# Splitting the norms of a diffusion backbone into context and latent token pairs, and moving the second gates into the output projection

## The chip, the core and the metric

One core of a Trainium2 chip (trn2) runs the whole kernel. The metric is the device time of one execution in microseconds (us). The kernel before has a median of 2002.39 us over 3 runs (2002.33 to 2003.32).

## What is computed

Two layers over 512 tokens of width 1024: 256 context tokens (two tiles of 128, numbers 0 and 1) and 256 latent tokens (tiles 2 and 3). All arithmetic is float32; each large product is made of three products of split operands (high x high, high x low, low x high).

```python
for l in range(2):
    h  = modulate(rmsnorm(x,  norm_mix[l]), mod[0],   mod[1])      # latent tokens
    hc = modulate(rmsnorm(xc, norm_mix[l]), mod_c[0], mod_c[1])    # context tokens
    pl, pc = split_columns(h @ w_in[l]), split_columns(hc @ w_in[l])
    # attention, latent attention and recurrence on pl, pc
    x = x + mod[2] * (concat @ w_out[l])
    h = modulate(rmsnorm(x, norm_ffn[l]), mod[3], mod[4])
    # layer 0 does the same to xc; layer 1 has only the latent tokens here
    y = swiglu(h) if l == 0 else moe_swiglu(h)      # dense, then top 2 of 8 experts
    x = x + mod[5] * y
return rmsnorm(x, norm_final)
```

## The kernel before

`x` holds four token tiles of 128 x 1024. Weights come through SP in slabs of up to 128 x 2048 (1 MB) into a ring of three (`raw`). `Splitter` (L373) makes of each slab a high part on ScalarE (L395) and a low part on VectorE (L398), again in rings of three: slab i can be split once the products of slab i-3 are done, and SP can load slab i once both parts of slab i-3 are made. The engines run lists of instructions in order, written out by hand; semaphores tie them. `split.up_to(i)` in the list of ScalarE or VectorE is the place where it makes the parts that are not made yet, up to slab i.

`project` (L740) makes one 512-column half of a projection: slab by slab, within a slab tile by tile, three products per block of 128 rows. Each tile has its own accumulator bank `acc[t]`. VectorE then multiplies with the gate and adds to `x` (`add_gated`, L2020 and L2021).

A norm stage is a chain over all tiles at once. ScalarE squares and sums each row of `x` (`squares_of_x`, L1275), VectorE makes the mean (L1678), ScalarE loads the table for the root and takes it (L1280), VectorE takes the reciprocal (L1680) and writes the normalised tiles `xn` (L1682). TensorE transposes them into four `tmp` banks (L806, shown as L771), VectorE modulates the even column blocks (L1705) and ScalarE the odd ones (L1294), both into `hf`; ScalarE makes the high part `hT_hi` (L1299), VectorE the low part `hT_lo` (L1714). There are three such stages after the first: behind the output projection of layer 0 (feeding the feed-forward chunks `gu`), behind the feed-forward of layer 0 (feeding the gate products of layer 1, L836), and behind the output projection of layer 1 (feeding the experts). Barriers over three engines (`phase_end`) stand at the ends of the stages.

`gates(i)` spreads a gate vector over all partitions: small products on TensorE (L1081), a copy by ScalarE into `gate_all` (L1473), in four quarters of two banks. The first gates are made before the output projection, the second after it, into the same `gate_all`; the second ones run beside the norm's start.

The feed-forward of layer 0 has 11 `gu` chunks of 256 hidden columns in two groups, and after each group the down projection in two halves (`down`, five and six chunks of hidden rows, three slabs per half). Down halves are made by `project` too.

## Time and profile before

| what | value |
|---|---|
| median of 3 runs | 2002.39 us |
| profiled execution | 1996.17 us, its span 1994.2 us |
| TensorE busy (PE) | 1868.8 us |
| VectorE busy (DVE) | 1256.5 us |
| ScalarE busy (ACT) | 1060.7 us |
| mean granted TensorE clock | 0.97 |

The span runs from the first to the last instruction. All rows are of one execution. The stages around the change lie at 385 to 476 us (output projection, norm and first chunk of layer 0), 797 to 874 us (last down half, norm and gate products) and 1096 to 1132 us (output projection and norm of layer 1). The three products of one block are shown as single instructions of TensorE. The granted clock is 1.00 at 2.4 GHz and 0.50 at 1.2 GHz.

### The profile page before, as it was taken

The page shows a single profiled execution, that of the slowest core. Times are in us where ns is not written, and L with a number is a line of the kernel's source. Part 1 is how long each engine was busy: PE and PEld are TensorE (multiplying, and loading weights), DVE is VectorE, ACT ScalarE, POOL GpSimd, SP SyncE. Part 2 cuts the span into 40 slices and gives each one's busy share as a digit, 9 for nine tenths or more (in the row PEclk, how much of TensorE's full clock was granted, in tenths as well). Part 3 has the DMA queues.
Part 4 walks back from the last instruction along what each step waited for, and adds up shares of the span by engine and source line. Part 5 has one row for each costly group of instructions (what it writes and reads, how often), then busy time and mean ns, then how long its engine had stood idle before and what let it go on. Part 6 is the DMA issues. An engine that isn't in the chain of part 4 may idle for free.

```text
span 1994.2 us, 27438 instructions
## 1 busy us (share of the span) xinstructions
PE 1868.8 (94%) x9302; PEld 1493.1 (75%) x9302; DVE 1256.5 (63%) x1753; ACT 1060.7 (53%) x1487; POOL 97.1 (5%) x148
## 2 busy tenths in 40 slices
PE   5999999889999999798989879999999999999996
PEld 3888855667888888677846758888888888888885
DVE  2645455453323333543564369898989898989896
ACT  3633255432222222442345348787878787878784
POOL 0253000000000000023100000000000000000000
PEclk8999999999999999898999979999999999999999
DMA  8311158212223222221237069999999999999994
GB/s 303 123 57 56 43 192 306 73 64 72 98 84 106 80 101 79 80 98 64 77 125 234 2 221 360 330 362 329 357 333 359 334 360 334 360 332 355 335 358 170
DMA packets 292059, 404.00 MB, mean 203 GB/s; under 512 B 13584, under 2 KB 225680, under 8 KB 291984
## 3 DMA queue, kind: packets, MB, share of 16 engines
q1 hardware_dynamic: 291984, 402.99, 59.7%
q8 instruction: 49, 0.80, 0.2%
q14 instruction: 26, 0.21, 0.0%
HBM read 401.89 MB, written 1.05 MB: 202 GB/s over the span
## 4 chain that ended last, share of the span: by engine, by line
PE 52%; DVE 3%; ACT 2%; issue 1%; DMA 0%; POOL 0%; DVEq 0%; ACTq 0%; PEldq 0%
PE acc L691 36%; PE acc L933 4%; PE tmp L673 1%; PE acc L836 1%; PE tmp L685 1%; PE acc L660 1%; PE tmp L660 1%; PE acc L760 1%; PE acc L1050 1%; PE acc L782 1%; PE tmp L884 1%; PE acc L636 0%; PE tmp L1028 0%; PE acc L771 0%; ACT w_hi L395 0%
## 5 line engine op out<-in xcount | busy, mean ns | idle before, releaser
L1612 DVE TENSOR_TENSOR w_lo<-raw,w_hi 128x1024 fp32r<-128x1024 f32 x528 | 628.2, 1223 | 84.4 <-ACT w_hi L1223 80.3
L1223 ACT ACTIVATE w_hi<-raw 128x1024 fp32r<-128x1024 f32 x528 | 548.1, 1059 | 129.9 <-PE acc L691 51.0
L691 PE MATMUL acc<-w_hi,hg_hi 128*128 128x512 f32 x704 | 282.9, 402 | 6.2 <-DVE w_lo L1612 6.2
L691 PE MATMUL acc<-w_hi,hg_lo 128*128 128x512 f32 x704 | 276.0, 392 | 0.0
L691 PE MATMUL acc<-w_lo,hg_hi 128*128 128x512 f32 x704 | 275.5, 391 | 0.0
L398 DVE TENSOR_TENSOR w_lo<-raw,w_hi 128x2048 fp32r<-128x2048 f32 (+2 forms) x68 | 152.9, 2264 | 167.3 <-ACT w_hi L395 167.0
L395 ACT ACTIVATE w_hi<-raw 128x2048 fp32r<-128x2048 f32 (+2 forms) x68 | 125.5, 1869 | 147.0 <-PE acc L760 123.5
L760 PE MATMUL acc<-w_hi,hT_hi 128*128 128x512 f32 x448 | 176.1, 393 | 8.4 <-PEq L423 5.3
L760 PE MATMUL acc<-w_hi,hT_lo 128*128 128x512 f32 x448 | 174.9, 390 | 0.0
L760 PE MATMUL acc<-w_lo,hT_hi 128*128 128x512 f32 x448 | 174.8, 390 | 0.0
L691 PEld LDWEIGHTS acc<-w_hi,hg_hi 128*128 128x128 f32 x704 | 132.9, 189 | 33.2 <-issue 6.4
L691 PEld LDWEIGHTS acc<-w_hi,hg_lo 128*128 128x128 f32 x704 | 132.7, 189 | 28.3
L691 PEld LDWEIGHTS acc<-w_lo,hg_hi 128*128 128x128 f32 x704 | 133.1, 189 | 25.0
L691 PE MATMUL acc<-w_hi,eT_hi 128*128 128x512 f32 x352 | 139.0, 395 | 0.0
L691 PE MATMUL acc<-w_hi,eT_lo 128*128 128x512 f32 x352 | 137.3, 390 | 0.0
L691 PE MATMUL acc<-w_lo,eT_hi 128*128 128x512 f32 x352 | 137.1, 389 | 0.0
L933 PE MATMUL acc<-w_hi,hT_hi 128*128 128x512 f32 (+3 forms) x304 | 121.1, 398 | 4.5 <-DVE w_lo L398 4.5
L933 PE MATMUL acc<-w_lo,hT_hi 128*128 128x512 f32 (+3 forms) x304 | 116.4, 383 | 0.0
L933 PE MATMUL acc<-w_hi,hT_lo 128*128 128x512 f32 (+3 forms) x304 | 116.3, 382 | 0.0
L760 PEld LDWEIGHTS acc<-w_hi,hT_hi 128*128 128x128 f32 x448 | 84.5, 189 | 26.8 <-PEq L423 5.5
L760 PEld LDWEIGHTS acc<-w_hi,hT_lo 128*128 128x128 f32 x448 | 84.4, 188 | 17.7
L760 PEld LDWEIGHTS acc<-w_lo,hT_hi 128*128 128x128 f32 x448 | 84.5, 189 | 17.1
(286 smaller groups left out, 2805.5 us busy)
## 6 DMA issues: line engine op xcount, KB each, us to landing
raw<-moe_w_gate SPq DMA_DIRECT2D x176, 512.0 KB, 6.0
raw<-moe_w_up SPq DMA_DIRECT2D x176, 512.0 KB, 6.5
raw<-moe_w_down SPq DMA_DIRECT2D x176, 512.0 KB, 5.2
raw<-w_mod SPq DMA_DIRECT2D x96, 512.0 KB, 4.9
raw<-w_in SPq DMA_DIRECT2D x44, 512.0 KB, 4.6
raw<-ffn_w_gate SPq DMA_DIRECT2D x22, 512.0 KB, 3.7
raw<-ffn_w_up SPq DMA_DIRECT2D x22, 512.0 KB, 4.8
raw<-ffn_w_down SPq DMA_DIRECT2D x20, 512.0 KB, 4.8
```

What stands on the lines that cost most here:

```text
L395: nc.scalar.activation(hi, src, ACT.Copy).then_inc(*hi_split.did(i))
L398: nc.vector.tensor_tensor(lo, src, hi.bitcast(F32), ALU.subtract).then_inc(*lo_split.did(i))
L660: mm = nc.tensor.matmul(gather_banks[r][:, o:o + P], part[:, t, k * P:(k + 1) * P], pick_tok[:, t, :], start=(t == 0), stop=(t == 1))
L673: nc.tensor.matmul(scatter_banks[r][:, :], pick_slot[:, t, :], y_sb[:, n * 512:(n + 1) * 512], start=True, stop=True)\
L685: mm = nc.tensor.transpose(tmp[j % 2][:, c * P:(c + 1) * P], e_tok[:, j % 2, c * P:(c + 1) * P], ident)
L691: mm = nc.tensor.matmul(bank[:, :], st[:, k0 + kk, :], e_moving(wt, q, kk, n0), start=(first and kk == 0 and wt is w_hi and st is st_hi), ...
L760: mm = nc.tensor.matmul(acc[t][:, 0:bb - a], st[:, k, t * P:(t + 1) * P], wt[:, kk, a:bb], start=(s == 0 and kk == 0 and st is stat_hi and ...
L782: mm = nc.tensor.matmul(bank[32 * kk:32 * kk + 32, :], cond_act[:, 4 * kh + kk, :], view(raw, i, 4, 512)[:, kk, :], start=(kh == 0), stop= ...
L836: mm = nc.tensor.matmul(acc[g][:, :], wt[:, kk, cols], mv[:, 4 * s + kk, :], start=(s == 0 and kk == 0 and wt is hi and mv is hT_hi), stop ...
L933: mm = nc.tensor.matmul(acc[t][:, 0:bb - a], st[:, 4 * kh + kk, t * P:(t + 1) * P], wt[:, kk, a:bb], start=(kh == 0 and kk == 0 and st is ...
L1223: nc.scalar.activation(e_half(w_hi, q, half), e_half(raw, q, half), ACT.Copy).then_inc(*sig("e_hi").did((q, half)))
L1612: tt(e_half(w_lo, q, half), e_half(raw, q, half), e_half(w_hi, q, half).bitcast(F32), ALU.subtract).then_inc(*sig("e_lo").did((q, half)))
```

## The change

The norm behind the output projection of layer 0, and the one behind its feed-forward, are each made for a pair of tiles at a time: context (0, 1), then latent (2, 3). The product before the norm is made pair by pair, with all its slabs gone through twice (`project_pairs`), and so is the product behind it (the first `gu` chunk; the gate products of layer 1, which then have 256 columns instead of 512). TensorE's list has the transposes of the context pair inside the latent pair's products, and those of the latent pair inside the context pair's products of the next projection. The squares are made in halves of 512 columns. A throw-away root (`preload_root`) stands ahead of the real ones. Each pair is modulated in a buffer of four pieces (`hf_pair`, laid over `act_tok`), in two rounds. The barriers at these two stages are gone.

The second gates are made between the two halves of the output projection, in both layers, into rows of their own; layer 1 makes only the latent tiles' gates, half of the quarters. `gate_all` grows from 2 to 4 rows, `upd` shrinks to one buffer. The norm behind the output projection of layer 1 keeps its form and its barriers.

```diff
+            def project_pairs(key, slab_keys, k_firsts, stat_hi, stat_lo, free_signal, between, stationary=None):
+                for pair, tiles in enumerate(SEGMENTS):
+                    for s, sk in enumerate(slab_keys):
...
+                        pe.wait_ge(*lo_split.at(i))
+                        if stationary:
+                            pe.wait_ge(*stationary(pair, s))
...
+                        if pair and not last_s:
+                            mm.then_inc(*slab_used.did(i))
+                        between(pair, s)
+            def segment_transposes(l, which, sg):
+                pe.wait_ge(*sig("xn_ready").at((l, which, sg)))
+                for b in range(4):
+                    if sg:
+                        pe.wait_ge(*sig("modulated_by_act" if b % 2 else "modulated_by_dve").at((l, which, 0, bank_ks(b)[1])))
...
+                def project_gates_by_segment():
+                    for sg in range(2):
...
+                        for s in range(2):
...
+                            pe.wait_ge(*lo_split.at(i))
+                            pe.wait_ge(*sig("h_lo").at((l, 0, sg, 2 * s + 1)))
...
+                            if (sg, s) == (0, 0):
+                                segment_transposes(l, 0, 1)
...
 # TensorE, behind attention
-                for n in range(2):
-                    project(("out", l, n), [("out", l, n, kh) for kh in range(2)], [0, 4], hT_hi, hT_lo, act_t,
-                pe.wait_ge(*sig("acc_added").at((l, "out", 1, 3)))
+                project(("out", l, 0), [("out", l, 0, kh) for kh in range(2)], [0, 4], hT_hi, hT_lo, act_t,
                 gates(1)
-                pe.wait_ge(*sig("gate_all").at((l, 1, 3)))
-                phase_end(pe, "pe", "out")
-                norm_transposes(1, act_t)
+                if l == 0:
+                    def context_transposes(pair, s):
+                        if (pair, s) == (1, 0):
+                            pe.wait_ge(*sig("gate_all").at((0, 1, 3)))
+                            segment_transposes(0, 1, 0)
...
+                    def latent_transposes(pair, s):
+                        if (pair, s) == (0, 0):
+                            segment_transposes(0, 1, 1)
...
 # ScalarE, layer 0 behind attention
+                    split.up_to(slab_at[("out", l, 1, 0)])
+                    gates(1)
+                    split.up_to(slab_at[("out", l, 1, 1)])
+                    for t in range(TILES):
+                        half_square(0, 1, (0, "out"), 0, t)
+                    preload_root(56)
+                    split.up_to(slab_at[("gu", 0, 0, 0)])
+                    for sg, pair in enumerate(SEGMENTS):
+                        for t in pair:
+                            half_square(0, 1, (0, "out"), 1, t)
+                            if t == 2:
+                                split.up_to(slab_at[("gu", 0, 0, 1)])
+                        segment_root(0, 1, sg)
+                        segment_high(0, 1, sg)
...
 # ScalarE, start of layer 1
+                    for sg, pair in enumerate(SEGMENTS):
+                        for t in pair:
+                            half_square(1, 0, key, 1, t)
+                        segment_root(1, 0, sg)
+                        split.up_to(slab_at[("in", 1, "gates", sg)])
+                        segment_high(1, 0, sg)
...
 # VectorE, layer 0 behind attention
+                    split.up_to(slab_at[("gu", 0, 0, 0)])
+                    for sg, pair in enumerate(SEGMENTS):
+                        for t in pair:
+                            added((l, "out"), 1, t)
+                        segment_normalised(l, 1, sg, lambda: split.up_to(slab_at[("gu", 0, 0, sg)]))
+                        segment_rest(l, 1, sg)
...
 # VectorE, last down half of layer 0
+                            for sg, pair in enumerate(SEGMENTS):
+                                for t in pair:
+                                    added(key, n, t)
+                                segment_normalised(l + 1, 0, sg, lambda: None)
+                                segment_rest(l + 1, 0, sg)
+                                split.up_to(slab_at[("in", l + 1, "gates", sg)])
```

`segment_normalised` makes the mean, runs what it is given as `meanwhile`, waits for the root and writes the two tiles. `segment_rest` and `segment_high` are VectorE's and ScalarE's lists for one pair: modulate two blocks each, high and low parts of two blocks at a time, twice; the second round waits for the low parts of the first.

## Rows read from the trace of the kernel before

**Rows 1.** The page's busy time, share of the span and instructions.
```profile
PE 1868.8 (94%) x9302; PEld 1493.1 (75%) x9302; DVE 1256.5 (63%) x1753; ACT 1060.7 (53%) x1487; POOL 97.1 (5%) x148
```
**Rows 2.** Stretches: length, busy per engine, granted clock, DMA share, GB/s.
```profile
429.47:453.10 23.63, 9.85 (x64) 8.80 (x65) 13.48 (x27) 17.95 (x31) 0.00 (x0) 0.77 0.00 1
453.10:476.20 23.10, 23.10 (x96) 19.03 (x97) 5.70 (x5) 4.35 (x5) 0.00 (x0) 0.94 0.28 92
824.30:842.00 17.70, 5.62 (x33) 5.21 (x33) 13.16 (x26) 11.36 (x21) 0.00 (x0) 0.71 0.19 59
842.00:863.80 21.80, 21.80 (x96) 18.09 (x97) 6.78 (x9) 8.98 (x14) 0.00 (x0) 1.00 0.12 40
1118.80:1126.50 7.70, 4.10 (x32) 3.72 (x32) 3.38 (x8) 4.80 (x8) 0.00 (x0) 1.00 0.01 2
```
**Rows 3.** Timeline, norm of layer 0: start, length, engine, line, work, idle before.
```profile
430.30 0.69 DVE L2021 TENSOR_TENSOR x<-x,upd 128x512 f32<-128x512 f32 x1
431.05 2.05 PE L1081 MATMUL tmp<-const,mod_cols 128*128 128x128 f32 x16 [1.58 <-DVE x L2021]
...
435.02 1.06 ACT L1275 ACTIVATE act_tok<-x 128x1024 f32<-128x1024 f32 x1
...
436.19 1.28 ACT L1280 ACT_TABLE_LOAD   x1
...
437.48 0.21 ACT L1280 ACTIVATE small<-small 128x4 f32<-128x4 f32 x1
...
437.93 2.74 DVE L1682 TENSOR_SCALAR xn<-x,small 128x1024 f32<-128x1024 f32 x4
...
442.94 3.36 PE L771 MATMUL tmp<-const,xn 128*128 128x128 f32 x28 [0.93 <-PEq L423]
...
444.09 1.02 ACT L1294 ACTIVATE hf<-tmp,mod_cols,scale_col 128x256 f32<-128x256 f32 x2 [1.46 <-PE tmp L771]
445.01 1.15 ACT L1299 ACTIVATE hT_hi<-hf 128x512 fp32r<-128x512 f32 x2
445.67 1.29 DVE L1714 TENSOR_TENSOR hT_lo<-hf,hT_hi 128x512 fp32r<-128x512 f32 x2
...
453.10 0.76 PE L760 MATMUL acc<-w_hi,hT_hi 128*128 128x512 f32 x1 [5.33 <-PEq L423]
```
**Rows 4.** Timeline, TensorE, first and last of 48 products of 256 columns.
```profile
863.83 0.28 PE L855 MATMUL tmp<-hT_hi,w_hi 128*128 128x256 f32 x1
...
869.46 0.28 PE L855 MATMUL tmp<-hT_hi,w_lo 128*128 128x256 f32 x1
```
**Rows 5.** Timeline, ScalarE and VectorE, a high and a low part.
```profile
407.74 1.92 ACT L395 ACTIVATE w_hi<-raw 128x2048 fp32r<-128x2048 f32 x1 [8.96 <-PE acc L760]
```
```profile
820.89 2.29 DVE L398 TENSOR_TENSOR w_lo<-raw,w_hi 128x2048 fp32r<-128x2048 f32 x1 [8.59 <-ACT w_hi L395]
```
**Rows 6.** Timeline of TensorE after two gaps, and the stretch after the second.
```profile
1132.26 3.36 PE L630 MATMUL tmp<-const,hT_hi 128*128 128x128 f32 x16 [2.88 <-PEq L423]
...
1135.45 1.91 PE L630 MATMUL tmp<-const,hT_lo 128*128 128x128 f32 x16
```
```profile
874.28 0.58 PE L933 MATMUL acc<-w_hi,hT_hi 128*128 128x256 f32 x1 [4.54 <-DVE w_lo L398]
...
878.93 0.39 PE L933 MATMUL acc<-w_hi,hT_hi 128*128 128x256 f32 x1
```
```profile
874.00:877.00 3.00, 2.72 (x12) 2.72 (x13) 3.00 (x6) 3.00 (x3) 0.28 (x1) 0.50 0.51 151
```
**Rows 7.** Timeline, TensorE, first product of the last down half.
```profile
796.82 0.47 PE L760 MATMUL acc<-w_hi,aT_hi 128*128 128x512 f32 x1 [0.38 <-DVE x L2021]
```
**Rows 8.** Chain of work, layer 1: second half of the output projection, transposes behind.
```profile
1107.63 11.18 PE acc L760 x48
...
1126.54 0.64 PE tmp L771 x4
```
**Rows 9.** DMA issues: KB each, median us to landing.
```profile
raw<-ffn_w_up SPq DMA_DIRECT2D x22, 512.0 KB, 4.8
```

More of the change, by code:

```diff
@@ L399, in up_to, with gate_row, gate_parts, bank_ks @@
                     self.n += 1
+        SEGMENTS = ((0, 1), (2, 3))
+        def gate_row(l, i, j):
+            return gate_all[:, 2 * i + j if l == 0 else i, :]
+        def gate_parts(l):
+            return [(j, n) for j in range(2 if l == 0 else 1) for n in range(2)]
+        def bank_ks(b):
+            return [4 * (b // 2) + b % 2 + 2 * c for c in range(2)]
+        def xn_pair(l, t):
+            return xn[:, t, :] if l == 0 else gate_all[:, t % 2, :]
         def active(l):
@@ L1073, in gates @@
                 def gates(i):
-                    for q in range(4):
-                        j, n = divmod(q, 2)
+                    for q, (j, n) in enumerate(gate_parts(l)):
                         if q >= 2:
@@ L1139, in _, with context_transposes @@
                             ss = list(range(0, nk, 4))
+                            if g == len(FF_GROUPS) - 1 and n == 1:
+                                def context_transposes(pair, s):
+                                    if (pair, s) == (1, 0):
+                                        segment_transposes(1, 0, 0)
+                                project_pairs(("down", l, g, n), [("down", l, g, n, s) for s in ss], ss, aT_hi, aT_lo,
+                                              lambda t, g=g, n=n: sig("acc_added").at((l, "down", g, n, t)), context_transposes)
+                                continue
                             project(("down", l, g, n), [("down", l, g, n, s) for s in ss], ss, aT_hi, aT_lo, range(TILES),
@@ L1325, in _ @@
                 else:
-                    norm_high(l, 0, range(TILES))
+                    key = (0, "down", len(FF_GROUPS) - 1)
+                    for t in range(TILES):
+                        half_square(1, 0, key, 0, t)
+                    preload_root(57)
+                    for sg, pair in enumerate(SEGMENTS):
[4 more added lines that the diff above has]
+                        segment_high(1, 0, sg)
                 a0 = act_t[0] * P
@@ L1511, in _ @@
                         for n in range(2):
-                            split.up_to(slab_at[("down", l, g, n, (nk - 1) // 4 * 4)] + 2)
-                    act.wait_ge(*sig("aT_hi").at((l, 2 * FF_CHUNKS - 1)))
-                    for t in range(TILES):
-                        act.wait_ge(*sig("acc_added").at((l, "down", len(FF_GROUPS) - 1, 1, t)))
-                        squares_of_x(l + 1, 0, t)
-                    norm_roots(l + 1, 0, range(TILES))
-                    phase_end(act, "act", "ffn")
+                            ahead = 0 if n and g == len(FF_GROUPS) - 1 else 2
+                            split.up_to(slab_at[("down", l, g, n, (nk - 1) // 4 * 4)] + ahead)
                 else:
```

219 lines of the change are left out of this document (170 added, 49 removed).

## The prediction

> **What bounds the kernel now.** I read the page's busy times first: TensorE is busy for 1868.8 of 1994.2 us [rows 1], so only time in which it has no products can be won. The stretches then give the places that the change touches. Between the output projection and the first feed-forward chunk of layer 0 TensorE has 23.63 us without a product, and the first chunk then takes 23.10 us at a clock of 0.94; between the feed-forward of layer 0 and the gate products of layer 1 it has 17.70 us; in layer 1 the norm behind the output projection has 7.70 us before its transposes start [rows 2]. The reader is to see there that VectorE and ScalarE take turns and neither is full (13.48 and 17.95 of 23.63 us): these are chains, not a full engine.
>
> The timeline shows the chain [rows 3]: last add of the residual, squares, a table load, a root, four normalised tiles, transposes, then modulation, high part and low part by turns, and products only when all is done (453.10). A product of 512 columns comes every 0.227 us (96 in 21.80) [rows 2], one of 256 every 0.120 us (47 steps from 863.83 to 869.46) [rows 4]. Splitting a slab costs ScalarE 1.92 us and VectorE 2.29 us [rows 5].
>
> **Second gates of layer 0.** They move from beside the norm to between the two column halves of the output projection. Sixteen of their products take 2.05 us [rows 3]; 32 take 4.1 us, now all on TensorE's path, if ScalarE copies each quarter within the 1.03 us of the next; it is free then. So the second half starts at 407.5 + 4.1 = 411.6. ScalarE is now queued behind the gates with the high part of the last output slab: last copy to 412.3, high part to 414.3, low part to 416.6. TensorE wants it at 411.6 + 24 x 0.227 = 417.1. It is covered by 0.4 us; each us later than that is lost.
>
> **Layer 0, context pair.** Its products end at 422.5 (48 x 0.227 after 411.6). ScalarE meanwhile does four half squares (a full one is 1.06 us plus a read [rows 3]; I take 0.78 for a half with its read, between 0.5 and 1.25), the table load of 1.28 us, the high part of the first gate-up slab: ends 420.8; VectorE's low part 423.2. Only then come the two adds of 1.45 us each (two operations like that of 430.30): 426.1. Square 0.8, two scalar steps 0.4, root 0.3, reciprocal 0.2, two tiles of 0.70 (half of four in 2.74): ready at 429.5. TensorE asks for it halfway through the latent pair, at 428.0: a wait of 1.5 us (0 to 3). Sixteen transposes take 1.9 us (28 in 3.36). The latent pair ends at 429.5 + 1.9 + 5.45 = 436.9.
>
> **Layer 0, latent pair.** VectorE and ScalarE need per pair four modulations of 0.5 us and four high parts of 0.58 or low parts of 0.65 each [rows 3], in two rounds on one four-piece buffer where the second round waits for the first; with the hand-overs I get 4.5 us from first transpose to first half and 7.6 us to all. Context is done at 437.1. TensorE's first gate-up pass over context runs from 436.9 to 442.4 unhindered. But VectorE is in order: the latent adds come after the context low parts, 437.1 to 440.0; ScalarE puts the high part of the second gate-up slab between the two latent squares (to 442.4), VectorE its low part between mean and reciprocal (to 445.0), then reciprocal and two tiles: ready at 446.6. TensorE stands from 442.4 to 446.6, 4.2 us (2 to 6), transposes to 448.6, and has 72 products left: 465.0. Before, the chunk ended at 476.2 [rows 2]. That is 11.2 us won before the clock.
>
> **What the wait costs in clock.** After 2.88 us without work, sixteen transposes took 3.36 us; the next sixteen 1.91. After 4.54 us the granted clock is 0.50, its level of 1.2 GHz, and the next 22 products of 256 columns took 4.65 us for 21 steps, 0.221 each instead of 0.120: 2.1 us lost [rows 6]. After 1.58 us, sixteen small products still took 2.05 [rows 3]. So the wait of 1.5 us costs nothing, that of 4.2 us between 0 and 2.1; what follows it are sixteen transposes, so I take the row with the same work, 3.36 - 1.91 = 1.45. Layer 0 wins 11.2 - 1.45 = **9.8 us** (rounded up).
>
> **Layer 1, first norm.** The last down half starts at 796.82 [rows 7]; three slabs (4, 4 and 2 blocks) are gone through twice. The context pair ends at 796.8 + 60 x 0.227 = 810.4; adds to 812.1, square, mean, root, reciprocal (the table is there) and two tiles: 815.4. TensorE asks at 810.4 + 5.45 = 815.9: no wait. The slab is free only when the second pair has passed it, so ScalarE stands before the high part of the first gate slab until 815.9 (to 817.9), and the context norm is done at 824.1. The latent pair ends at 815.9 + 1.9 + 36 x 0.227 = 826.0. Low part of the gate slab on VectorE: 824.1 to 826.4; the context gate products over rows 0 to 3 start at 826.5 and end at 832.3 (48 x 0.120). Latent adds to 829.4, squares to 830.4, tiles to 832.7; transposes on TensorE to 834.7. Now comes the wait that the code makes: the **low part of the second gate slab** is queued on VectorE behind the whole latent norm, where it was made at 820.89 before [rows 5]: 832.8 + 7.6 = 840.4, plus 2.29 = 842.7. TensorE stands 8.0 us (6 to 10), with half the work still to do: 144 products x 0.120 = 17.3 us, ending at 860.0. Before, the gates ended at 863.8. So 3.8 us, and after a stand of 8 us the clock is surely at its lower level; by the row with 256 columns that costs 2.1 us. Layer 1's first norm wins **1.7 us**. The cutting itself costs 192 x 0.120 - 96 x 0.227 = 1.2 us, which is in these sums.
>
> TensorE: Matmul & The Clock Gate (the Trainium skill, section Back-to-back issue gap) gives N / 2.4 + 2.5 ns for one isolated product at full clock; by it the cutting would cost 192 x 0.109 - 96 x 0.216 = 0.2 us, an estimate that is 1.0 us kinder than the rows.
>
> **Layer 1, second norm.** Of the second gates two quarters are left, 2.05 us on TensorE between the halves; before, the 48 products of the second half began at 1107.63 as the last but one link of that chain behind VectorE's add, a wait that the gates now cover and that I put at 0.7 us, so they end some 1.3 us later. But the gates no longer stand between the tiles and the transposes (1118.8 to 1126.54) [rows 8]: the chain is then add 1.5, square 1.2, load 1.3, root and reciprocal 0.4, tiles 1.4, hand-over 0.2, some 6.1 us instead of 7.7. The halved first gates give between 0 and 2.05 us; two low-part splits of 2.29 us cover most, I take 0.3. Together 1.6 - 1.3 + 0.3 = **0.6 us** (-0.5 to 1.5).
>
> **Table load.** The load of 1.28 us follows its predecessor and is followed by the root with no gap (436.19 to 437.48) [rows 3]. It leaves both chains because a throw-away root comes earlier. ScalarE: Activation LUTs (the Trainium skill, section What ACT_TABLE_LOAD costs) adds a drain of about 1.38 us to each switch; by that the preload would push layer 0's context chain, which runs through the same queue, 1.4 us later and the win in layer 0 would be 8.4 us, an estimate. The row shows no such drain.
>
> **Moved queues.** SP loads a slab once both parts of the one three before it are made, so each split that moves later moves a load. A load lands 4.8 us after issue [rows 9]. The last output slab's low part moves to 416.6, so the slab after next lands at 421, wanted after 447; the gate slabs of layer 1 were loaded during the down products. I cost SP at nothing. GpSimd has no part here: its work waits for the scans.
>
> **The sum.** 9.8 + 1.7 + 0.6 = 12.1 us. The profiled execution took 1996.17 us with a span of 1994.2, the runs a median of 2002.39; the difference lies outside this change. 1996.17 - 12.1 = 1984.1, and for the median 2002.39 - 12.1 = **1990.3 us**.
>
> **Rivals.** (a) The clock hardly falls. For it: after 1.58 us the work ran at full speed. Against: the 2.88 and 4.54 us rows. It gives back the 3.5 us: 1986.8. Chance 0.17. (b) The halves do not overlap as written: the context norm meets TensorE's order late at both places, because the adds stand behind the slab's split (layer 0) or the split behind a slab not yet free (layer 1). Waits of 3 and 2 us more, 2 to 3 us each with clock: some 7 us less, 1997. For it: VectorE's queue is the term in both chains. Against: its parts all have rows. Chance 0.15. (c) **Slower**: the weight ring. Before, three slabs were split ahead when the feed-forward began; now the first two come just in time. If the ring never catches up, each of the 22 gate-up slabs of layer 0 makes TensorE wait; it decides from 12.1 / 22 = 0.55 us each, and at 1.0 us each the time is 2002.4 - 12.1 + 22 = 2012.3. Against: a slab is used for 48 x 0.227 = 10.9 us and split in 4.2. Chance 0.03. (d) It does not do what it says: some wait on one engine keeps the latent tiles behind the whole feed-forward chunk, nothing is won: 2002. Chance 0.05. The forecast has 0.60.
>
> **Numbers.** The forecast's own bounds: waits 0 to 3, 2 to 6, 6 to 10, clock 0 to 4.2, last norm -0.5 to 1.5: taken together about 5 us each way. The range 1984.5 to 1997 takes in (a) and nearly all of (b). A measurement of this kernel can tell about 0.2%, 4 us, from no change: faster means under 1998.4. Forecast, (a) and 0.11 of (b) are faster, 0.88; 0.03 of (b) and (d) are the same, 0.08; (c) and the last 0.01 of (b) are slower, 0.04.
>
> **What would show it.** Context transposes about 1.5 us after TensorE's last product at layer 0 and none at layer 1; a gap of 4 us before the latent transposes, ended by the tiles; a gap of 8 us in the gate products, ended by a low-part split; the first chunk done about 9.8 us earlier, the gate products 11.5 us earlier in all. I am wrong if TensorE's products slow down beside the norm work (0.227 us rising), if the gap in the gates is missing, or if ScalarE's half squares take much over 0.78 us.

## The result and the profile after

The changed kernel took 1979.38 us (median of 4 runs, 1976.81 to 1981.34) against 2002.36 us (4 runs) for the kernel before: a ratio of 0.9886, 95% interval 0.9869 to 0.9903. A second comparison gave 1981.87 us (6 runs) against 1998.5 us (23 runs), 0.9912, 0.9893 to 0.9931. The forecast was 1990.3 us, its range 1984.5 to 1997.0: the direction was right, the size of the gain too small, and both medians lie below the range.

The profiled execution took 1979.4 us with a span of 1977.6 us, against 1996.17 and 1994.2: 16.8 us less where 12.1 were forecast. The page's first part, beside [rows 1], shows that TensorE's busy time is nearly the same, 1867.1 us against 1868.8 (with 64 instructions more): of the 16.6 us by which the span is shorter, 14.9 are time without products.

```profile
PE 1867.1 (94%) x9366; PEld 1495.9 (76%) x9366; DVE 1258.4 (64%) x1761; ACT 1061.2 (54%) x1503; POOL 97.0 (5%) x148
```

Layer 0, the timeline of TensorE: the second gates, the start of the second half, the context pair's transposes, then the latent pair's and the product behind them. These answer to [rows 3].

```profile
407.90 3.79 PE L1164 MATMUL tmp<-const,mod_cols 128*128 128x128 f32 x32
411.45 0.47 PE L807 MATMUL acc<-w_hi,hT_hi 128*128 128x512 f32 x1
...
428.75 1.94 PE L829 MATMUL tmp<-const,xn 128*128 128x128 f32 x16 [0.69 <-DVE xn L1860]
...
443.88 1.97 PE L829 MATMUL tmp<-const,xn 128*128 128x128 f32 x16 [2.28 <-DVE xn L1860]
445.60 0.48 PE L807 MATMUL acc<-w_hi,hT_hi 128*128 128x512 f32 x1
```

The reader is to see two waits, 0.69 and 2.28 us, where the kernel before had 1.58, 5.13, 0.93, 0.82 and 5.33 us. The first chunk's last product starts at 461.81, where it started at 476.06 before. VectorE's timeline shows what the latent wait consists of: the last context low parts, the first of the latent adds behind them, the slab's low part that stands between mean and reciprocal, then the tiles.

```profile
433.87 1.29 DVE L1880 TENSOR_TENSOR hT_lo<-act_tok,hT_hi 128x512 fp32r<-128x512 f32 x2 [0.25 <-ACT hT_hi L1438]
435.20 0.69 DVE L2216 TENSOR_TENSOR upd<-acc,gate_all 128x512 f32<-128x512 f32 x1
...
440.00 2.29 DVE L400 TENSOR_TENSOR w_lo<-raw,w_hi 128x2048 fp32r<-128x2048 f32 x1
442.21 0.16 DVE L1856 RECIPROCAL small<-small 128x2 f32<-128x2 f32 x1
442.40 1.42 DVE L1860 TENSOR_SCALAR xn<-x,small 128x1024 f32<-128x1024 f32 x2
```

ScalarE's timeline has a second part of it: the slab's high part stands ahead of the last square, which could otherwise have started with the last add's end at 438.07.

```profile
437.28 1.91 ACT L397 ACTIVATE w_hi<-raw 128x2048 fp32r<-128x2048 f32 x1
439.09 0.61 ACT L1412 ACTIVATE act_gate<-x 128x512 f32<-128x512 f32 x1
...
440.09 0.20 ACT L1417 ACTIVATE small<-small 128x2 f32<-128x2 f32 x1 [0.30 <-DVE small L1853]
```

The high part holds the square up by 1.0 us, and the low part holds the reciprocal up from the root's end at 440.29 to 442.21, by 1.9 us.

Layer 1's gate products, TensorE: the latent transposes without a wait, a stop of 6.85 us at the second gate slab's low part, then products every 0.213 us (826.73 to 832.07, 25 steps in 5.34) and only then every 0.120 (five steps from 832.38 to 832.98).

```profile
817.37 1.91 PE L829 MATMUL tmp<-const,gate_all 128*128 128x128 f32 x16
826.13 0.58 PE L895 MATMUL acc<-hT_hi,w_hi 128*128 128x256 f32 x1 [6.85 <-DVE w_lo L400]
...
826.73 0.41 PE L895 MATMUL acc<-hT_hi,w_lo 128*128 128x256 f32 x1
...
832.07 0.36 PE L895 MATMUL acc<-hT_hi,w_hi 128*128 128x256 f32 x1
...
832.38 0.28 PE L895 MATMUL acc<-hT_hi,w_lo 128*128 128x256 f32 x1
...
832.98 0.28 PE L895 MATMUL acc<-hT_lo,w_hi 128*128 128x256 f32 x1
```

VectorE in the same stretch: the last latent low parts, and right behind them two slabs' low parts in a row.

```profile
822.46 1.29 DVE L1880 TENSOR_TENSOR hT_lo<-act_tok,hT_hi 128x512 fp32r<-128x512 f32 x2 [0.24 <-ACT hT_hi L1438]
823.79 4.49 DVE L400 TENSOR_TENSOR w_lo<-raw,w_hi 128x2048 fp32r<-128x2048 f32 x2
```

Layer 1's output projection, TensorE: the wait ahead of it was 1.32 us before and is 4.56 us now; the two gate quarters left, between the halves; and the norm's transposes. The rows of before come first, then those of the changed kernel.

```profile
1096.08 0.50 PE L760 MATMUL acc<-w_hi,hT_hi 128*128 128x512 f32 x1 [1.32 <-DVE hT_lo L2009]
...
1126.54 2.01 PE L771 MATMUL tmp<-const,xn 128*128 128x128 f32 x14 [0.93 <-PEq L423]
```

```profile
1080.90 0.50 PE L780 MATMUL acc<-w_hi,hT_hi 128*128 128x512 f32 x1 [4.56 <-DVE hT_lo L2205]
...
1093.54 1.95 PE L1164 MATMUL tmp<-const,mod_cols 128*128 128x128 f32 x16
...
1112.42 3.45 PE L829 MATMUL tmp<-const,xn 128*128 128x128 f32 x16 [6.02 <-DVEq L443]
```

The stretches (length, busy of each engine, granted clock, DMA share, GB/s) give the clock at each of these places, and answer to [rows 2, 6]. The last line but one is the kernel before, from the first output product of layer 1.

```profile
422.50:443.80 21.30, 18.40 (x89) 14.91 (x87) 16.29 (x28) 9.20 (x19) 0.00 (x0) 1.00 0.18 52
443.88:448.00 4.12, 4.12 (x27) 3.70 (x28) 2.41 (x5) 2.67 (x6) 0.00 (x0) 1.00 0.73 241
819.20:832.40 13.20, 6.35 (x31) 6.27 (x31) 7.99 (x8) 6.51 (x9) 0.00 (x0) 0.61 0.40 127
832.40:846.10 13.70, 13.70 (x117) 13.70 (x116) 0.05 (x1) 3.26 (x6) 0.00 (x0) 1.00 0.05 17
1096.08:1100.08 4.00, 4.00 (x18) 3.31 (x19) 2.29 (x1) 1.23 (x1) 0.00 (x0) 1.00 0.16 61
1080.90:1084.90 4.00, 4.00 (x11) 3.16 (x11) 2.39 (x3) 0.00 (x0) 0.00 (x0) 0.57 0.27 104
```

In layer 0 the clock stays at 2.4 GHz behind the 2.28 us; in layer 1 it is at or near 1.2 GHz behind both waits. The norm behind that output projection pays too: behind its wait of 6.02 us the sixteen transposes take 3.45 us (3.65 in the second trace), where fourteen took 2.01 us before, behind 0.93. From the first transpose to the router's it is 6.18 us against 5.72.

For the comparisons below the timeline of TensorE is cut at the starts of three pairs of instructions that every kernel has. A: from the first output product of layer 0 to the first transposes of hidden tiles (`act_tok`). B: from the first product of the last down half to the first query product of layer 1. C: from the first output product of layer 1 to the router's transposes (of `hT_hi`). Times in us, one profiled execution each; medians are of all runs of that kernel, next to the median of the kernel before on the same chip.

| kernel | A | B | C | median | before beside it |
|---|---|---|---|---|---|
| before | 101.53 | 67.01 | 36.18 | 2002.36 | |
| before_again | 102.98 | 67.05 | 36.18 | 1999.88 | 1998.5 |
| after | 86.92 | 63.61 | 37.70 | 1979.38 | 2002.36 |
| after_again | 86.90 | 63.26 | 38.53 | 1981.87 | 1998.5 |
| l0norm_old | 104.83 | 63.28 | 38.85 | 1998.07 | 1998.5 |
| l1norm_old | 86.95 | 67.04 | 38.56 | 1986.84 | 1998.5 |
| gates_only | 104.93 | 67.02 | 38.52 | 2002.08 | 1999.35 |
| early_gate_slab | 86.90 | 54.09 | 38.63 | 1970.75 | 1999.35 |
| early_both | 84.55 | 54.08 | 38.35 | 1969.71 | 1999.35 |
| filler_quarters | 86.91 | 63.40 | 36.08 | 1978.28 | 1999.35 |
| early_and_quarters | 84.55 | 54.10 | 36.12 | 1966.77 | 2000.32 |
| longer_wait | 89.97 | 63.32 | 38.55 | 1985.35 | 2000.32 |
| no_preload | 86.40 | 63.77 | 38.56 | 1980.13 | 2000.32 |

In the first pair of traces A gives 14.6 us, B 3.4 and C -1.5, 16.5 us together; all that lies outside A, B and C adds 0.2 (16.67 us between the ends of the last products, 1979.95 and 1963.28). That 0.2 is what is left of larger terms of both signs: the last stage, from the first expert product on, is 808.96 us before and 806.21 after, while the stage from layer 1's first attention transposes to its first output product is 91.74 and 93.23. The latter is 91.36 in the second trace of the changed kernel; the first trace has a granted clock of 0.77 over 1002.67:1017.67 and the second 1.00 in the same stretch of work. A, B and C repeat to a few tenths in most kernels (A of the kernel before, 101.53 and 102.98, and C of the changed one, 37.70 and 38.53, do not), so they carry the argument and the medians only back it.

### The profile page after: what moved, and what is told of

It is laid out like the page before. It is cut to its first block and busy times, and to the rows that moved or that the text cites. A ratio compares the mean times of both kernels' runs of the same rounds, so it can differ in the third digit from the quotient of the medians.

```text
span 1977.6 us, 27619 instructions
## 1 busy us (share of the span) xinstructions
PE 1867.1 (94%) x9366; PEld 1495.9 (76%) x9366; DVE 1258.4 (64%) x1761; ACT 1061.2 (54%) x1503; POOL 97.0 (5%) x148
## 5 line engine op out<-in xcount | busy, mean ns | idle before, releaser
L780 PE MATMUL acc<-w_hi,hT_hi 128*128 128x512 f32 x384 | 151.2, 394 | 6.0 <-DVE hT_lo L2205 6.0
L780 PE MATMUL acc<-w_hi,hT_lo 128*128 128x512 f32 x384 | 150.2, 391 | 0.0
L780 PE MATMUL acc<-w_lo,hT_hi 128*128 128x512 f32 x384 | 150.0, 391 | 0.0
L2257 DVE TENSOR_TENSOR aT_lo<-tmp,aT_hi 128x512 fp32r<-128x512 f32 x22 | 14.2, 686 | 122.3 <-ACT aT_hi L1675 122.3
L1259 POOL TENSOR_TENSOR dec<-cum,cum_k 128x256 f32<-128x256 f32 (+1 forms) x72 | 49.1, 703 | 841.8 <-DVE cum_k L1999 757.6
L780 PEld LDWEIGHTS acc<-w_hi,hT_hi 128*128 128x128 f32 x384 | 72.6, 189 | 21.2 <-DVE hT_lo L2205 6.6
```

Source lines behind the costliest of these rows:

```text
L780: mm = nc.tensor.matmul(acc[t][:, 0:bb - a], st[:, k, t * P:(t + 1) * P], wt[:, kk, a:bb], start=(s == 0 and kk == 0 and st is stat_hi and ...
L1259: return nc.gpsimd.tensor_tensor(o, a, b, ALU.subtract)
L2257: tt(aT_lo[:, kc, :], tmp[(2 * j + c) % 3][:, :], aT_hi[:, kc, :].bitcast(F32), ALU.subtract).then_inc(*sig("aT_lo").did((l, 2 * j + c)))
```

## The experiments

### The two kernels once more

No edit; the same pair measured again, to see what repeats.

> The kernel before, against itself. Its profiled execution took 1996.17 us, its other runs 2000.03 to 2003.32. Theory A (the win of the change is the chain time that left TensorE's path): another profiled execution shows where the 4 to 7 us come and go, outside the three stages that the change touches, and the stages from the output projection to the first chunk (90.6 us from the first output product of layer 0 to the second chunk) and from the last down half to the queries of layer 1 (67.0 us) are the same within 0.5 us. Rival B (the stages themselves vary, through the clock after each wait): these two stages differ by 2 us or more between the two profiles, and part of the measured 23 us is luck. Ratio to before 1.000.

> The changed kernel again, for its interval and a second profile. Both theories: 1977 to 1981 us. Theory A: the wait before the latent transposes of layer 0 is again about 2.3 us with no fall of the clock, the one in the gate products of layer 1 about 6.9 us with one. Rival B: in this profile the clock falls after the short waits too, and the time is 3 us up.

Measured: before_again has a ratio of 1.0002 (0.9985 to 1.0019) to the kernel before, whose 23 runs lie between 1992.31 and 2005.57 us. The changed kernel is at 0.9912. So the 23.0 us between the first two medians is partly how those few runs lay; 16.6 us is the second comparison's figure, and the first two traces say 16.8.

Stage B of the kernel before repeats to 0.04 us, as theory A has it. Stage A does not, it differs by 1.45: behind the same waits (1.58, 5.13 and 0.93 us) the norm's 32 transposes took 6.03 us in one piece in the second trace, and 3.36 and 0.66 in the first, and the first 4 us of the chunk had a granted clock of 0.50 against 0.65. That is rival B's mechanism, in a smaller size than its 2 us. In the changed kernel the waits repeat, 2.28 us with the clock at 1.00 behind it, and 6.86 with 0.50, so there theory A holds.

### One norm put back at a time

In l1norm_old the norm ahead of layer 1 is the old one over four tiles, in l0norm_old the one behind layer 0's output projection; the gates stay moved in both. With a norm go back the products made pair by pair around it, the half squares, the throw-away root and the barriers, so the runs price these together.

The core of l0norm_old, TensorE behind the second gates (the other branch is layer 1's, over four tiles with barriers); the lists of ScalarE and VectorE likewise:

```diff
                 gates(1)
-                if l == 0:
+                if False:
...
                 else:
                     project(("out", l, 1), [("out", l, 1, kh) for kh in range(2)], [0, 4], hT_hi, hT_lo, act_t,
...
-                    pe.wait_ge(*sig("gate_all").at((l, 1, 1)))
+                    pe.wait_ge(*sig("gate_all").at((l, 1, len(gate_parts(l)) - 1)))
```

> Of the changed kernel, only the norm ahead of layer 1 is put back to four tiles at once. Theory A: that norm was worth what the two profiles show, from the last down half to the queries 67.0 us before and 63.6 after: 3.4 us, so 1982.8 us. My prediction had 1.7: 1981.1. Rival B: the split of this norm carries half of the 23 us, 1990 us.

> Of the changed kernel, only the norm of layer 0 behind its output projection is put back to four tiles at once; the second gates stay inside the projection, the norm ahead of layer 1 stays split. Theory A: from the first output product to the second chunk it was 90.6 us before and 76.0 after, 14.6 us. The moved gates alone cost 4.1 us on TensorE's path and give back the 2.2 us that they held up the transposes, so this kernel has some 92.5 us there: 16.5 us more than the changed kernel, 1995.9 us. My prediction had 9.8 for both together: 1991. Rival B: half of the win elsewhere, 1988 us.

Measured: l1norm_old 1986.84 us, 5.0 more than the changed kernel, by stage B 3.8 more (67.04 against 63.26). The median lies between theory A's 1982.8 and rival B's 1990; the ratio, 0.9932 (0.9912 to 0.9952), takes in theory A's time (0.9921) and not rival B's (0.9957). Stages A and C are those of the changed kernel and B gives 3.8, so the stages speak for theory A, and 1.2 us of the difference of the medians stay outside them. l0norm_old 1998.07 us, ratio 0.9988 (0.9973 to 1.0002): without layer 0's part nearly nothing of the gain is left. Its stage A is 104.83 us, which is 1.9 to 3.3 more than in the kernel before: the gates no longer lie in the hole of the norm, and the hole is about as long. Theory A holds: it had 16.5 us more than the changed kernel, the medians give 16.2 and stage A 17.9. Its timeline of TensorE, and the stretch of the hole:

```profile
446.17 6.04 PE L829 MATMUL tmp<-const,xn 128*128 128x128 f32 x32 [11.63 <-DVEq L443]
...
457.20 0.76 PE L780 MATMUL acc<-w_hi,hT_hi 128*128 128x512 f32 x1 [4.99 <-PEq L443]
```
```profile
430.00:460.00 30.00, 13.37 (x60) 11.49 (x59) 17.60 (x29) 15.78 (x27) 0.00 (x0) 0.68 0.09 33
```

One wait of 11.63 us stands where the kernel before had 5.13, 0.93 and the gate products between them, and the transposes take 6.04 us for 32 at the lower clock. So the split is worth 104.8 - 86.9 = 17.9 us in A, of which moving the gates costs 1.9 to 3.3.

### The moved gates alone

Both norms are the old ones.

```diff
-                if l == 0:
-                    project_gates()
-                else:
-                    project_gates_by_segment()
+                project_gates()
```

> One part alone: the second gates are made inside the output projection as in the changed kernel, and both norms are the old ones, over all four tiles. Theory A (what TensorE does elsewhere in the projection does not shorten the chain of the norm; the earlier run with layer 0's norm put back had that stage at 104.8 us, against 101.5 to 103.0 before and 86.9 after): layer 0 costs 2 to 3 us more than in the kernel before, layer 1's first norm the same 67.0 us as before, layer 1's output stage 1.5 to 2.4 more: 2002 to 2005 us against 1999 to 2002 before. Rival B (moving the gates fills a part of the hole by itself): 1996 us or less.

Measured: 2002.08 us, ratio 1.0017 (1.0006 to 1.0029), A 104.93, B 67.02, C 38.52. Theory A holds: this part alone makes the kernel slower, by 2.7 us in the medians (1.2 to 5.8 by the interval) and by 1.95 to 3.4 in A and 2.3 in C by the stages. The stages' sum, 4.3 to 5.7 less 0.4 for the first gates, is more than the difference of the medians but within its interval. The first 4 us behind layer 1's wait, at the lower clock:

```profile
1100.02:1104.02 4.00, 4.00 (x9) 3.13 (x10) 2.38 (x3) 0.00 (x0) 0.00 (x0) 0.50 0.28 103
```

Whether the split norm would do as well with the gates left where they were was not tried.

### The second gate slab split earlier

In the changed kernel both of its parts come behind everything that the latent pair's norm needs. Here ScalarE makes the high part behind the context pair's high parts and VectorE the low part right behind the latent `xn`.

```diff
 # ScalarE
-                        split.up_to(slab_at[("in", 1, "gates", sg)])
+                        split.up_to(slab_at[("in", 1, "gates", 0)])
                         segment_high(1, 0, sg)
+                        split.up_to(slab_at[("in", 1, "gates", 1)])
 # VectorE
                                 segment_normalised(l + 1, 0, sg, lambda: None)
+                                if sg:
+                                    split.up_to(slab_at[("in", l + 1, "gates", 1)])
                                 segment_rest(l + 1, 0, sg)
```

> The changed kernel, with one thing moved ahead of layer 1's first gates: ScalarE makes the high part of the second gate slab right behind the context pair's high parts, and VectorE makes its low part right behind the latent pair's xn, ahead of the latent pair's modulation; before, both came behind all of that pair's work. Theory A (the 6.9 us that TensorE waits behind the second gate slab's low part in layer 1, and the 2.4 us that it then loses at half clock, are only a matter of order): both go, the stage from layer 1's last down half to its queries falls from 63.3 us to about 54 to 56, the whole to about 1973 to 1974 us against 1981.9. Rival B (VectorE is simply full in this stretch: what the slab no longer waits for, the latent tiles do): the gate products then wait 4.5 us later for the latent low parts, the stage falls by 4 us at most, the whole is 1978. Rival C (the slab ahead of the latent modulation makes the wait of the latent transposes' followers longer and the clock falls there): no gain, 1981 to 1982.

Measured: 1970.75 us, ratio 0.9862 (0.9846 to 0.9877), B 54.09: 9.2 to 9.5 us less, the wait of 6.85 and 2.3 to 2.7 lost to the clock. VectorE's timeline, then TensorE's:

```profile
814.09 1.42 DVE L1861 TENSOR_SCALAR gate_all<-x,small 128x1024 f32<-128x1024 f32 x2
815.42 2.28 DVE L400 TENSOR_TENSOR w_lo<-raw,w_hi 128x2048 fp32r<-128x2048 f32 x1
817.62 0.99 DVE L1876 TENSOR_SCALAR act_tok<-tmp,scale_col,mod_cols 128x256 f32<-128x256 f32 x2
```
```profile
815.86 1.91 PE L829 MATMUL tmp<-const,gate_all 128*128 128x128 f32 x16
817.76 0.39 PE L895 MATMUL acc<-hT_hi,w_hi 128*128 128x256 f32 x1
```

The low part lies where VectorE would have waited for the transposes anyway (0.98 us in the changed kernel), so the modulation starts at 817.62, beside the end of the transposes (815.86 + 1.91 = 817.77). Theory A; rival B, that VectorE is simply full, and rival C fall: from 812 to 836 us TensorE is never without a product, while VectorE is busy for about half of it.

```profile
812.00:836.00 24.00, 24.00 (x202) 23.77 (x201) 12.35 (x18) 12.24 (x21) 0.00 (x0) 1.00 0.38 118
```

### The same order in layer 0

```diff
 # VectorE, layer 0 behind attention
-                        segment_normalised(l, 1, sg, lambda: split.up_to(slab_at[("gu", 0, 0, sg)]))
+                        segment_normalised(l, 1, sg, lambda: None)
+                        split.up_to(slab_at[("gu", 0, 0, sg)])
```

ScalarE's high part of that slab moves ahead too, from between the two latent squares to behind the context pair's high parts. The other slab's order, from the run before, stays in.

> As early_gate_slab, and the same order in layer 0 too: the second gate-up slab's high part behind the context pair's segment of high parts, its low part behind the latent pair's xn. Theory A: in layer 0 the latent transposes no longer wait the 2.3 us that the trace shows ahead of them (VectorE's 2.3 us of low part now stands behind xn), so the stage from the first output product to the second slab's products falls by about 2 us, the whole to about 1971.5 us. Rival B: the low part then stands between the latent xn and its modulation, the latent tiles' own low parts come 2.3 us later, and the up products wait for them instead: layer 0 gives 0, the whole is that of early_gate_slab.

Measured: A 84.55, 2.35 us less; 1969.71 us in all, ratio 0.9851 (0.9836 to 0.9866). The transposes come without a wait, and VectorE's low part lies beside them:

```profile
442.23 1.91 PE L829 MATMUL tmp<-const,xn 128*128 128x128 f32 x16
```
```profile
440.34 1.42 DVE L1860 TENSOR_SCALAR xn<-x,small 128x1024 f32<-128x1024 f32 x2
441.67 2.28 DVE L400 TENSOR_TENSOR w_lo<-raw,w_hi 128x2048 fp32r<-128x2048 f32 x1
```

The wait of 2.28 us in the changed kernel's trace was the order of this one slab. Its low part alone accounts for about 1.9 us of it, the time for which it held up the reciprocal; the rest goes with the high part, which no longer stands ahead of the last square. The two were not moved one at a time. The latent tiles' own low parts do not make the up products wait, as rival B had it. The 1.0 us between the medians of early_gate_slab and early_both does not settle it alone; stage A does.

### Two gate quarters that nobody reads

Layer 1's first gates keep four quarters, two of which are never used; they only give TensorE work ahead of the output projection.

```diff
-            return [(j, n) for j in range(2 if l == 0 else 1) for n in range(2)]
+            return [(j, n) for j in range(2 if l == 0 or i == 0 else 1) for n in range(2)]
```

> The changed kernel, but layer 1's first gates keep all four quarters (the two that nobody reads until the second gates are made again), so that TensorE has products while the attention's last low part is made. Before the change the first output product of layer 1 waited 1.32 us there, after it 4.56 us, and then the granted clock of the next 4 us was 0.50 to 0.57 instead of 1.00. Theory A (the clock falls because TensorE has nothing to do in that wait): the wait is short again, the clock stays at 1.00 over the output products, the stage from the first output product to the router's transposes falls from 38.2 to about 36 us, the stage ahead of it grows by 1 us at most, the whole is 1 to 2 us less than the changed kernel's: 1980 to 1981 us against 1981.9. Rival B (the clock is not tied to that wait): the stage stays at 38 us and the two quarters more cost 3 us: 1984 to 1985 us.

Measured: 1978.28 us, ratio 0.9900 (0.9885 to 0.9915), C 36.08 against 37.70 and 38.53, and the stage ahead of it, from layer 1's first attention transposes, 91.74 us against 91.36 in the changed kernel's second trace (the kernel before has 91.74 too). TensorE's timeline and the 4 us from the first output product:

```profile
1076.58 2.05 PE L1164 MATMUL acc<-const,mod_cols 128*128 128x128 f32 x16 [0.88 <-ACT gate_all L1624]
...
1080.39 0.50 PE L780 MATMUL acc<-w_hi,hT_hi 128*128 128x512 f32 x1 [1.31 <-DVE hT_lo L2205]
```
```profile
1080.39:1084.39 4.00, 4.00 (x18) 3.29 (x18) 2.38 (x3) 1.23 (x1) 0.00 (x0) 1.00 0.17 64
```

Eighteen products in 4 us instead of eleven (nine in the second trace). Theory A: removing the two quarters gives back 0.4 us on TensorE and costs 1.6 to 2.4 by the clock. Extra work that no result needs makes these two stages shorter here. The difference of the medians (1978.28 against 1979.38 and 1981.87) points the same way, but is near what the runs spread, and the changed kernel was not run on that chip.

### Both together

> The changed kernel with both slabs' low parts early (as in early_both, which measured 1969.7 us) and layer 1's first gates back to four quarters (as in filler_quarters, 1978.3 against 1981.9 and 1979.4 of the changed kernel). Theory A (the two work in different places, and their gains add): 1967 to 1968.5 us. Rival B (the clock at layer 1's output products depends on more than that wait, and the quarters cost what they give): 1969.5 us, no gain over early_both.

Measured: 1966.77 us (1959.37 to 1969.88), ratio 0.9839 (0.9808 to 0.9870); A 84.55, B 54.10, C 36.12: each stage has the better of the two kernels' values. By the stages the gains add. The median is the lowest of all, 33.6 us under the kernel before beside it and some 13 to 15 under the changed one; from early_both it differs by 2.9 us, which the spread of five runs each does not settle.

```profile
PE 1856.3 (95%) x9382; PEld 1491.7 (76%) x9382; DVE 1257.4 (64%) x1761; ACT 1060.6 (54%) x1505; POOL 97.1 (5%) x148
```

TensorE is busy for 10.8 us less than in the changed kernel with 16 instructions more: time at the lower clock counts as busy. (Part of it lies in untouched stages of this one execution.)

### A longer wait ahead of the latent transposes

Three copies that nothing uses stand on VectorE between the mean and the reciprocal of the latent pair, behind the slab's low part.

```diff
                 meanwhile()
+                if l == 0 and sg:
+                    for _ in range(3):
+                        linked(nc.vector.tensor_copy(upd[:, :], x[:, 0, 0:512]))
                 dve.wait_ge(*sig("root").at((l, which, sg)))
```

> The changed kernel, with three copies of 0.69 us each on VectorE ahead of the latent pair's update in layer 0's output stage; nothing uses them. They come behind the context pair's part, so the wait of the latent transposes, 2.3 us in the changed kernel, becomes about 4.4 us. My forecast had taken 4.2 us for that wait and a lower clock behind it (1.45 us lost). Theory A (a wait of 4.4 us does lower the clock, one of 2.3 us doesn't, so the miss of 1.45 us hangs on the size of the wait): the granted clock behind the wait is under 0.9, the stage from the first output product to the second slab's products grows from 86.9 us to 90.3 to 91. Theory B (a wait of 4.4 us doesn't lower it either): clock 1.00 in that window, the stage grows by the 2.1 us of the copies to 89.0.

Measured: the copies took 1.34 us together, 0.45 each and not the 0.69 of an add, so the wait became 3.66 us, not 4.4. VectorE's timeline, TensorE's, and the stretch behind:

```profile
442.83 1.34 DVE L1850 COPY upd<-x 128x512 f32<-128x512 f32 x3
```
```profile
445.88 3.50 PE L829 MATMUL tmp<-const,xn 128*128 128x128 f32 x16 [3.66 <-DVE xn L1865]
```
```profile
445.88:450.00 4.12, 4.12 (x19) 4.00 (x20) 1.71 (x4) 2.06 (x4) 0.00 (x0) 0.59 0.42 147
```

The clock is 0.59 instead of 1.00, the sixteen transposes take 3.50 us instead of 1.97, and A grows by 3.07 us: 1.38 of wait and 1.69 of clock. Theory A. At this place 1.4 us more of waiting costs more than twice itself.

### No throw-away roots

```diff
-                    preload_root(56)
```

and the same in layer 1.

> The changed kernel without the two throw-away square roots that load ScalarE's table ahead of the context pair's statistics. The table (1.28 us in the trace) is then loaded when the first real root comes, inside the chain of the context pair. My term: the chain grows by 1.28 us at both places, of which 0.8 us is slack in layer 1, so +1.3 to +1.8 us: 1983 us. Rival by the Trainium skill (ScalarE: Activation LUTs, What ACT_TABLE_LOAD costs: a load also drains the engine), by the 1.28 us and as much again: +2.6 to +3.2 us, 1985 us. Rival C (the first half of the context chain has slack elsewhere, as the products of the last gates cover it): no change.

Measured: 1980.13 us, A 86.40 (0.5 less than with it), B 63.77 (0.2 to 0.5 more). ScalarE's timeline and VectorE's:

```profile
421.52 0.19 ACT L1412 ACTIVATION_READ_ACCUMULATOR act_gate<-x 128x1 f32 x1
421.72 1.28 ACT L1417 ACT_TABLE_LOAD   x1
423.02 0.20 ACT L1417 ACTIVATE small<-small 128x2 f32<-128x2 f32 x1
```
```profile
423.45 1.41 DVE L1858 TENSOR_SCALAR xn<-x,small 128x1024 f32<-128x1024 f32 x2
```

My own term, 1.3 to 1.8 us more, is refuted in layer 0 and too large in layer 1. The outcome is near rival C, for a reason that I had not written: in layer 0 the preload does not leave the chain, it only moves within it. With it the load stands ahead of the slab's high part, whose low part VectorE makes ahead of the context adds; without it, behind the last square. Either way 1.28 us are in the chain, and without the throw-away root the chain is 0.5 us shorter. In layer 1, where ScalarE is idle ahead of the squares, the load shows in the chain, and the slack of the context pair takes more than half of it: in the changed kernel its tiles are ready at 800.94 and the transposes start at 801.70. The 0.2 to 0.5 us in B are from one trace, and hardly more than B spreads in the kernels with this norm split (63.26 to 63.61). In these two places preloading could pay only where the engine that loads had time before the chain reached it. The Trainium skill (ScalarE: Activation LUTs, What ACT_TABLE_LOAD costs) adds a drain of about 1.38 us per switch; here the root starts 1.30 us after the load, and no gap stands on either side of it, so the trace does not agree.

## Why the prediction missed

The direction, the three places and the sequence of waits were as forecast. The steps that failed are the price of a pair's chain (7.6 us forecast, 6.4 measured, so the latent wait was 2.28 us instead of 4.2), the 1.45 us of clock behind that wait (nothing was lost), the sign of layer 1's second norm, and the anchor of the median. The first chunk's last product came 14.2 us earlier (476.06 and 461.81), not 9.8. Of the signs of being wrong none came: the gap in the gates was there, and products of 512 columns stayed at 0.227 us beside the norm work. The distance of 10.9 us between 1990.3 and 1979.38 has two parts. In the traces it is 16.8 won instead of 12.1, 4.7 us. The other 6.2 us come from "2002.39 - 12.1": I carried the distance between the profiled execution of before and its median over to the changed kernel, whose profiled execution and median are the same to 0.02 us. The kernel before has runs from 1992 to 2006 us, so a median of three was a weak anchor, and the range should have said so. In before_again the profiled execution lies 1.8 us above its median, so the distance of 6.2 us was chance; that the changed kernel's two first figures coincide is partly chance too.

**Second gates of layer 0** (4.1 us, start of the second half at 411.6): measured 3.79 us and 411.45, with the output projection 0.4 us later. The last slab's low part came in time. Right, and 0.5 us too long, which is part of the 1.1 us in the next item.

**Context pair** (wait 1.5): measured 0.69. The transposes started 1.1 us earlier after the first output product than I had them (42.75 us against 43.86). Right within its bounds.

**Latent pair** (wait 4.2, "4.5 us from first transpose to first half and 7.6 us to all"): this is the first term that was mis-sized. The pair chain took 428.75 to 435.16, 6.4 us, and 4.0 to its first half (432.71). The latent chain from the last add to the tiles took 438.07 to 443.82, 5.75 us instead of 6.6. With the context's 1.1 this makes 1.1 + 1.2 + 0.85 = 3.1 us earlier; the wait was 2.28, at the edge of its bounds of 2 to 6. I had added up the operations with hand-overs that were too long; which of them was not measured one by one.

**The clock in layer 0** ("that of 4.2 us between 0 and 2.1 [...] I take 1.45"): the second mis-sized term, and it hung on the first. Behind 2.28 us nothing was lost; the run with 3.66 us at the same place lost 1.69. The row that I took was near for the wait I forecast and wrong for the wait that came. 9.8 + 3.1 + 1.45 = 14.4 of the 14.6 measured in A. Rival (a) had this clock in layer 0, though not in layer 1, and not the shorter chain, and its price of 1986.8 was short as well.

**Layer 1, first norm** (1.7): measured 3.4 to 3.8. The wait behind the second gate slab's low part came as named, 6.85 instead of 8.0 us, because the pair chain is 1.2 us shorter; the latent transposes also ended 1.2 us earlier after the last down half's start (36.7 against 37.9), which moves the end and not the wait. The clock took 2.7 us (826.13 to 846.17 is 20.0 us for 17.3 us of products, up to the first query), 2.1 forecast. 1.7 + 2.3 - 0.6 = 3.4. The mechanism is shown: with the slab split earlier both the wait and the lower clock are gone.

**The cut into 256 columns** (1.2 us by the rows, 0.2 by the Trainium skill's TensorE: Matmul & The Clock Gate, Back-to-back issue gap): the products of 256 columns still come every 0.120 us at full clock, as in the row of before; the page's N / 2.4 + 2.5 ns, given for one isolated product, would be 0.109, and this stream's steps do not agree with it. Its share was not isolated by a run.

**Layer 1, second norm** (+0.6, -0.5 to 1.5): wrong in sign, -1.5 to -2.4 in C. Where the filler quarters restore the clock of the output products, C is 36.08 against 36.18, a gain of 0.1 where the moved gates were to give 0.3. The chain before the transposes was right, 6.02 us (6.1 forecast) instead of 7.74, and the second half ended 1.16 us later (1.3 forecast); but behind the 6.02 us the transposes ran at a granted clock of 0.50, which cost 6.18 - 5.72 = 0.46 us and stood nowhere in the sum. The halved first gates gave 91.74 - 91.36 = 0.4, near the forecast 0.3, in the second trace; six of the other runs with two quarters have 91.33 to 91.36 there too, the first trace 93.23. The step that failed is "two low-part splits of 2.29 us cover most": I asked what the removed products would save and not what their absence would cost. The wait that they had broken up grew from 1.32 to 4.56 us and the clock fell behind it. I had weighed the clock at the two waits of the first two norms and left it out at this one and in the norm behind it.

**Rivals.** (b) no: both context norms met TensorE with 0.69 us or none. (c) no: from the end of A to the start of B, where the ring would have fallen behind, both kernels take the same time (309.65 and 309.64 us). (d) no.

## What to carry to other kernels

When a norm between two projections is split so that one half runs beside the other half's products, look next at what VectorE still does in the old order: here the whole second win, 9.2 to 9.5 us and 2.35 us, was to make a slab's low part in the gap where VectorE waits for transposes, and its high part earlier. Before small products are moved out of a hole or dropped as useless, check what the clock was while they stood there: a wait that they broke up can cost more at 1.2 GHz than they did. A preloaded table did not help here where the loading engine's queue was itself part of the chain, and a prediction should stand on several executions of the kernel before, not on the distance between one of them and a median of three.

## What the runs showed of the hardware that was not expected

- At one place, behind the same products, a wait of 2.28 us left the granted clock at 1.00 and one of 3.66 us was followed by 0.59 over 4.12 us, 1.69 us lost. In layer 1's output projection 1.31 us left it at 1.00, and waits of 3.8 to 5.3 us, in all nine traces there with only two quarters in the first gates, were followed by 0.50 to 0.57.
- Three VectorE copies of 128x512 took 1.34 us, 0.45 each, where an add or a multiply of the same shape takes 0.69.
- Sixteen products more on TensorE, whose result nobody reads, shortened the output projection and norm of layer 1 by 1.2 to 2.1 us net, with the clock at 1.00 instead of 0.50 to 0.57 behind the wait that they broke up.
